# Decays, scans and keys of the next chunk made within the current one, and merged sample-row transfers, in a hybrid decoder step on one Trainium2 core

**Profile.** One profiled execution on the slowest core, in us unless ns is written; L12 is line 12 of the kernel. 1 busy time (PEld: TensorE's weight loads), 2 busy tenths in 40 slices (PEclk: granted clock), 3 DMA queues, 4 the chain that ended last, 5 costly groups with the idle time before them and its releaser, 6 DMA issues.

```text
span 3114.0 us, 55619 instructions
## 1 busy us (share of the span) xinstructions
PE 2704.2 (87%) x21122; PEld 2601.3 (84%) x21122; DVE 1321.1 (42%) x2586; ACT 927.7 (30%) x1703; POOL 1086.7 (35%) x829
## 2 busy tenths in 40 slices
PE   3999799889987587999979997999898866879996
PEld 3999789869987477999979997898698866879995
DVE  4059567413453543132231794653234544422223
ACT  3222243212332322233332223332223323223331
POOL 2434233643321222343333342347333222124431
PEclk9999899999998688999989998999999987889998
DMA  3434433563522513433334344236444242143332
GB/s 137 117 104 115 149 81 89 173 194 107 191 76 73 149 48 84 114 83 80 79 103 122 99 113 142 79 105 208 148 142 144 75 124 94 45 131 84 85 78 82
DMA packets 178054, 346.41 MB, mean 111 GB/s; under 512 B 20736, under 2 KB 37904, under 8 KB 172864
## 3 DMA queue, kind: packets, MB, share of 16 engines
q1 hardware_dynamic: 153728, 285.44, 33.1%
q10 hardware_dynamic: 17856, 33.02, 2.8%
q0 software_dynamic: 6272, 25.17, 2.4%
HBM read 294.42 MB, written 49.14 MB: 110 GB/s over the span
## 4 chain that ended last, share of the span: by engine, by line
PE 55%; DVE 24%; DMA 6%; issue 4%; DVEq 4%; ACT 3%; SPq 2%; POOL 1%; ACTq 0%; POOLq 0%
PE gp L1019 41%; DMA raw<-in_w_in 3%; DVE sl L1825 3%; DVE sl L1823 3%; DVE sl L1826 2%; DVE gcs L1903 2%; DVEq L1902 1%; DVE sl L1752 1%; PE pCD L1229 1%; PE pCD L1205 1%; PE pCD L1412 1%; PE pAB L1412 1%; DVE xl L1461 1%; PE pCD L1354 1%; DVE sl L1603 1%
## 5 line engine op out<-in xcount | busy, mean ns | idle before, releaser
L659 POOL TENSOR_TENSOR wl<-raw,wh 128x512 fp32r<-128x512 f32 x752 | 1011.4, 1351 | 1882.6 <-ACT wh L725 1665.8
L1019 PE MATMUL gp<-xh,wh 128*128 128x260 f32 x6016 | 1270.7, 293 | 213.3 <-POOL wl L659 90.8
L1019 PE MATMUL gp<-xl,wh 128*128 128x260 f32 x6016 | 1234.2, 287 | 0.0
L1019 PE MATMUL gp<-xh,wl 128*128 128x260 f32 x6016 | 1233.5, 287 | 0.0
L1019 PEld LDWEIGHTS gp<-xh,wh 128*128 128x128 f32 x6016 | 956.4, 194 | 237.2 <-issue 84.9
L1019 PEld LDWEIGHTS gp<-xl,wh 128*128 128x128 f32 x6016 | 952.2, 194 | 0.0
L1019 PEld LDWEIGHTS gp<-xh,wl 128*128 128x128 f32 x6016 | 951.2, 193 | 0.0
L725 ACT ACTIVATE wh<-raw 128x512 fp32r<-128x512 f32 x752 | 465.1, 628 | 1288.8 <-PE gp L1019 1088.0
L2033 DVE TENSOR_TENSOR h<-h,gp 128x520 f32 (+1 forms) x32 | 22.3, 696 | 160.8 <-PE gp L1019 160.8
L1823 DVE MAX8 sl<-sl 40x8 f32<-40x1025 f32 x64 | 78.2, 1221 | 19.7 <-DMA sl<-tmp_scores 9.6
L2052 DVE TENSOR_TENSOR ub<-pAB,ub 128x520 f32<-128x520 f32 x16 | 11.2, 700 | 176.6 <-ACT ub L994 176.6
(11 more groups left out here) (360 smaller groups left out, 2278.3 us busy)
## 6 DMA issues: line engine op xcount, KB each, us to landing
raw<-in_w_in SPq DMA_DIRECT2D x496, 256.0 KB, 3.0
raw<-in_w_out SPq DMA_DIRECT2D x128, 256.0 KB, 2.9
raw<-in_w_gate SPq DMA_DIRECT2D x128, 256.0 KB, 2.9
out_u<-ub ACTq DMA_DIRECT2D x124, 260.0 KB, 2.1
sl<-out_u SPq DMA_DIRECT2D x28, 1040.0 KB, 7.8
sl<-tmp_usr SPq DMA_DIRECT2D x24, 256.0 KB, 8.4
h<-in_x SPq DMA_DIRECT2D x4, 1040.0 KB, 8.4
tmp_mix<-sl SPq DMA_DIRECT2D x4, 1040.0 KB, 4.6
```

What stands on the lines that cost most here:

```text
L659: pool.tensor_tensor(wl[s][:, :, :], raw[s][:, :, :], wh[s][:, :, :].bitcast(F32), ALU.subtract)\
L1019: last = pe.matmul(gp[q][:, j, 0:HALF], w[s][:, k, :], x[:, k0 + k, j, :], start=(start and k == 0 and w is wh and x is xh), stop=(stop an ...
```

**Timings so far.**

| | us |
|---|---|
| median of 3 runs (lowest to highest) | 3125.25 (3120.48 to 3129.84) |
| the profiled execution, its own time | 3115.79 |
| its span, first to last instruction | 3114.0 |
| PE busy in the span | 2704.2 (87%) |
| DVE, ACT, POOL busy | 1321.1, 927.7, 1086.7 |
| mean granted TensorE clock | 0.936 of full |

**Reference program.**

```
A: sparse softmax attention over the top keys picked by an indexer
B: retention, fixed decay per head, chunks of 128
C: mLSTM, exp input gate, sigmoid forget gate, running-max stabiliser, chunks of 128
D: GLA, data-dependent decay per key element, chunks of 128
h = h + concat(A, B, C, D gated by silu(z)) @ w_out
h = h + sigmoid(h @ ple_gw) * (pl @ ple_w)
```

```
mLSTM:  b = cumsum(f);  dlog[t,s] = b[t] - b[s] + i[s]  (s <= t);  m_inter = b + m
        m_t = max(m_inter, max_s dlog);  wts = exp(dlog - m_t);  sc = exp(m_inter - m_t)
        num = (q k^T * wts) v + sc * (q C);   den = max(|dot|, exp(-m_t));   h = num / den
        C, n, m are carried to the next chunk
GLA:    b = cumsum(a);  att[t,s] = sum_d q[t,d] k[s,d] exp(b[t,d] - b[s,d])  (s <= t)
        o = att v + (q exp(b)) S;   S = exp(b_last) S + (k exp(b_last - b))^T v
```

**Patch.**

**The plan.** The k-blocks are dealt out anew for M and G, see the first lines of the diff. The sums become: M.kq stays at 868; M3.out falls from 966 to 962, Ms.num stays at 992; G.logit and the point before G0.in stay at 1008 and 1022; G3.out falls from 1100 to 1090, Gs.state from 1120 to 1114, and the last 6 come after the samples' step.

**mLSTM loop.** `scans(0)` on DVE and `gates(0)` on ACT stand ahead of the loop. Within chunk c, DVE does `scans(c+1)` right after it has finished "ready", and ACT does `gates(c+1)` after "M.more", ahead of the square root. The gate rows have two buffers (`gc2`). PE waits for "gated" of chunk c-1 before it begins chunk c.

**GLA loop.** `scans`, `decays` and `scaled` of chunk 0 stand ahead of the loop. Within chunk c, DVE does `scans(c+1)` after masking, ACT `decays(c+1)` after its copies for chunk c, DVE `scaled(c+1)` after normalising chunk c and ahead of gating it. The decay of the state is first copied to `gcs`, since `tA` is overwritten. There is a new stretch of fill, "G.z", behind the turning of chunks 0 to 2.

**Sample rows.** The scratch `kq` is stored as two blocks `(x b d)`, the gates as `(x b a)` in elements of 4 bytes, and the `m_o` rows go to a scratch of their own. So `q32`, `k32`, `o32` and `c32` are one transfer each instead of four, and 8 transfers replace 20.

```diff
-    PLAN += [(f"M{_c}.in", 2), (f"M{_c}.more", 5), (f"M{_c}.out", 13), (f"M{_c}.z", 6 if _c < 3 else 0)]
-PLAN += [("Ms.num", 30), ("Ms.normed", 0), ("in end", KQ * IN_ITEMS), ("G.logit", 16)]
+    PLAN += [(f"M{_c}.in", 3), (f"M{_c}.more", 6), (f"M{_c}.out", 13), (f"M{_c}.z", 2 if _c < 3 else 0)]
+PLAN += [("Ms.num", 30), ("Ms.normed", 0), ("in end", KQ * IN_ITEMS), ("G.logit", 16), ("G.ready", 14)]
 for _c in range(T // C):
-    PLAN += [(f"G{_c}.ready", 14), (f"G{_c}.in", 2), (f"G{_c}.out", 7)]
+    PLAN += [(f"G{_c}.in", 3), (f"G{_c}.out", 8), (f"G{_c}.z", 8 if _c < 3 else 0)]
...
-                sp.dma_start(flat(0).rearrange("p (b n) -> p b n", b=B), ins["kq"][L, :, 0:256].partition_broadcast(P)).then_inc(mlstm_rows_landed, 16)
-                sp.dma_start(flat(2).rearrange("p (b n) -> p b n", b=B), ins["kq"][L, :, 256:512].partition_broadcast(P)).then_inc(mlstm_rows_landed, 16)
+                for i, where in ((0, q32), (1, k32)):
+                    sp.dma_start(flat(2 * i).rearrange("p (b n) -> p b n", b=B), kq_rows[L, i].partition_broadcast(P)).then_inc(mlstm_rows_landed, 16)
+                    sp.dma_start(where, kq_rows[L, i].rearrange("b (a d) -> (b a) d", a=H)).then_inc(mlstm_rows_landed, 16)
+                sp.dma_start(o32, mo_rows[L].rearrange("b (a v) -> (b a) v", a=H)).then_inc(mlstm_rows_landed, 16)
...
-                for a in range(H):
-                    rows = slice(a, H * B, H)
-                    sp.dma_start(q32[rows], ins["kq"][L, :, DK * a:DK * a + DK]).then_inc(mlstm_rows_landed, 16)
...
+                sp.dma_start(c32[:, 0:3], gate_rows[L].rearrange("x b a -> (b a) x"), allow_slow_non_contiguous=True).then_inc(mlstm_rows_landed, 16)
...
                     cuts.upto(f"M{c}.more")
+                    if c < NCH - 1:
+                        gates(c + 1)
                     root(L, f"M{c}", f"M{c}")
...
                     cuts.upto(f"G{c}.in")
+                    if c < NCH - 1:
+                        decays(c + 1)
                     root(L, f"G{c}", f"G{c}")
                     cuts.upto(f"G{c}.out")
+                    cuts.upto(f"G{c}.z")
...
                                                 pA[:, 0:256].rearrange("p (k t) -> p k t", k=2), ALU.mult).then_inc(dve_done, dve_at.step(f"M{c}.ready"))
+                    if c < NCH - 1:
+                        scans(c + 1)
...
                     last.then_inc(dve_done, dve_at.step(f"G{c}.masked"))
+                    if c < NCH - 1:
+                        scans(c + 1)
                     adds.upto(f"G{c}.in")
...
                     norm(L, f"G{c}", pD, False)
                     adds.upto(f"G{c}.out")
+                    if c < NCH - 1:
+                        scaled(c + 1)
                     gated(L, f"G{c}", slot[2], c)
+                    adds.upto(f"G{c}.z")
```

More of the change, by code:

```diff
@@ L232, in trunk @@
         gs = sb("gs", [P, 5, B])
-        gb = sb("gb", [P, 3, H, B])
+        gb = sb("gb", [P, 3, B, H])
         m0 = sb("m0", [P, B])
@@ L795, in mlstm, with gates @@
                 cuts.upto("M.kq")
-                for c in range(NCH):
+                def gates(c):
+                    gc = gc2[:, c % 2]
                     act.wait_ge(dve_done, dve_at.at(L, f"M{c}.scan"))
@@ L800, in mlstm @@
                     act.activation(gc[0:H, 6], gc[0:H, 3], ACT.Exp, scale=-1.0).then_inc(act_done, act_at.step(f"M{c}.exp"))
+                gates(0)
+                for c in range(NCH):
                     act.wait_ge(pe_done, pe_at.at(L, f"M{c}.in"))
@@ L828, in gla, with decays @@
                 cuts.upto("G.logit")
-                for c in range(NCH):
+                def decays(c):
                     b = lambda k, n=C: tA[:, k * C:k * C + n]
@@ L842, in gla @@
                     last.then_inc(act_done, act_at.step(f"G{c}.exp"))
-                    cuts.upto(f"G{c}.ready")
+                decays(0)
+                cuts.upto("G.ready")
+                for c in range(NCH):
                     act.wait_ge(pe_done, pe_at.at(L, f"G{c}.in"))
@@ L1134, in mlstm @@
                         pe.wait_ge(dve_done, dve_at.at(L, "M.kq"))
+                    else:
+                        pe.wait_ge(dve_done, dve_at.at(L, f"M{c - 1}.gated"))
                     for a in range(4):
@@ L1191, in gla @@
                 tiles.upto("G.logit")
+                tiles.upto("G.ready")
                 for c in range(NCH):
                     j, x = cols(c)
-                    tiles.upto(f"G{c}.ready")
                     pe.wait_ge(dve_done, dve_at.at(L, f"G{c}.ready"))
+                    if c:
+                        pe.wait_ge(dve_done, dve_at.at(L, f"G{c - 1}.gated"))
                     for a in range(4):
@@ L1214, in gla @@
                     turn_heads(L, f"G{c}")
+                    tiles.upto(f"G{c}.z")
                 sample_out(L, "Gs", 4)
@@ L1611, in mlstm, with scans @@
                 dve.tensor_scalar(y[:, 2:4], y[:, 2:4], DK ** -0.5, None, ALU.mult).then_inc(dve_done, dve_at.step("M.kq"))
-                for c in range(NCH):
+                def scans(c):
                     j, x = cols(c)
+                    row = lambda i: gc2[0:H, c % 2, i]
                     dve.drain()
@@ L1624, in mlstm @@
                     dve.tensor_copy(ms[0:H, c + 1:c + 2], row(3)[:, C - 1:C]).then_inc(dve_done, dve_at.step(f"M{c}.scan"))
+                scans(0)
+                for c in range(NCH):
+                    j, x = cols(c)
+                    dve.drain()
                     dve.wait_ge(pe_done, pe_at.at(L, f"M{c}.in"))
@@ L1731, in gla, with scans @@
                 dve.tensor_scalar(t, t, 1.0 / 16.0, None, ALU.mult).then_inc(dve_done, dve_at.step("G.decay"))
-                for c in range(NCH):
+                two = lambda ap: ap.rearrange("p (k t) -> p k t", k=2)
+                def scans(c):
                     j, x = cols(c)
@@ L1744, in gla, with scaled @@
                     last.then_inc(dve_done, dve_at.step(f"G{c}.bq"))
+                def scaled(c):
+                    j, x = cols(c)
                     dve.wait_ge(act_done, act_at.at(L, f"G{c}.exp"))
-                    two = lambda ap: ap.rearrange("p (k t) -> p k t", k=2)
+                    dve.tensor_copy(gcs[:, 2 * (c % 2):2 * (c % 2) + 2], tA[:, 256 + C - 1:512:C])
                     dve.scalar_tensor_tensor(two(qs), q[:, 0:2, j, x], DK ** -0.5, two(tB[:, 256:512]), ALU.mult, ALU.mult)
@@ L1753, in gla @@
                     last.then_inc(dve_done, dve_at.step(f"G{c}.ready"))
-                    adds.upto(f"G{c}.ready")
+                scans(0)
+                scaled(0)
+                adds.upto("G.ready")
+                for c in range(NCH):
                     dve.wait_ge(pe_done, pe_at.at(L, f"G{c}.in"))
```

26 lines of the change are left out of this document (13 added, 13 removed).

**Estimate beforehand.** PE's work, busy in 87% of the span, was taken as the floor, so only idle and low-clock time could be won. Terms summed to 24.9 us a layer, 50 for both: 3125.25 - 50 = 3075 us, range 3056 to 3105.

**Outcome.** The kernel now needs 1.7% less time.

The changed kernel takes 3070.4 us (median of four runs, 3062.8 to 3078.4) against 3126.1 us before: ratio 0.983, 95% interval 0.981 to 0.986, about 52 us less. Its profiled execution took 3078.4 us (span 3076.6), at the high side of its runs, as that of before was at the low side, so the two traces differ by 37 us only.

A forecast was written before the change was run, and what follows sets the result against it.

The forecast's parts named there:

- the likeliest case: The forecast itself: all terms together, 3065 to 3090 us, given a chance of 0.60.
- (a): mLSTM loop: exponentials made ahead of time remove PE's waits for them except chunk 0's; 2.2 us gained.
- (b): mLSTM loop: the new plan has PE need weights (wl) later in two chunks; 2.9 us gained.
- (c): Four k-blocks fewer up to M3.out, done in the samples' idle time instead; 2.9 us gained.
- (d): mLSTM samples: fewer transfers let the states arrive earlier; 6.5 us gained, bounds 4.0 and 8.3.
- My own sign: Samples' transfers: the forecast is wrong if rows land no earlier than 11 us behind the broadcasts' issue.
- transfers stay bound by their data: Rival, samples' transfers: earlier issue gains little, (d) is only 2 us; total 3084 us, chance 0.12.
- (e): GLA loop: PE's three waits after chunk 0's shrink from 15.5 to 3 us; 12.5 us gained.
- (f): GLA loop: less work at the low clock after waits; 4.5 us gained, bounds 1 and 8.
- (g): Given back: 4.3 us from fewer k-blocks in GLA samples' wait, 2.3 us from last six blocks and a cold start.
- The slower rival, by the clock: Rival, M and G: closer small matmuls keep PE at 1.2 GHz for longer; 3145 us, chance 0.03.
- The wait behind the keys: Rival, GLA loop: PE waits for DVE's gating after slow keys; (e) and (f) give 3 us; 3103 us, chance 0.15.

The follow-up runs named there:

- e3: The kernel before with only the mLSTM loop's part of the change, including its plan line; 3099 us, ratio 0.993.
- e8: The kernel before with only the mLSTM plan line changed, its code as before; 3132 us, ratio 1.004.
- e1: The kernel before with only the transfer part of the change; 3117 us, ratio 0.999.
- e5: The changed kernel with the samples' gates stored and loaded as before, 11 row loads; 3057 us, ratio 0.980.
- e6: The changed kernel with keys and queries (kq) stored and loaded as before, gates in the new 4-byte form; 3069 us, ratio 0.985.
- e12: The kernel before with only the samples' gates stored as 96 single values and read in that order; 3133 us, ratio 1.004.
- e9: e5 with the load of the states issued ahead of SP's wait for the kq store; 3054 us, ratio 0.979.
- e2: The kernel before with both loops' parts of the change, transfers as before; 3066 us, ratio 0.982.
- e4: The kernel before with only the GLA loop's part of the change, including its plan lines; 3090 us, ratio 0.990.
- e7: The kernel before with the mLSTM part's code alone, its plan line as before; 3102 us, ratio 0.995.
- e11: e5 with the scaled queries of the next GLA chunk computed seven times instead of once; 3095 us, ratio 0.991.
- e10: e5 with 6 instead of 8 k-blocks behind each GLA chunk, Gs.state raised from 24 to 30; 3056 us, ratio 0.979.

**Why the prediction was right, and where its steps were wrong.**

The forecast of 3075 us was right: measured 3070, in the range, and the likeliest case was the one that came. But it came in part by luck, out of a sum with two terms wrong in opposite directions: 6.5 us a layer for the transfers that did not come, and 5.1 us of clock in the mLSTM loop that I had put at nothing. Point by point, per layer:

- (a) Waits for exponentials, 2.2 us: right. The earlier trace rows had 4.7 and 4.0, after has 1.8 and 2.4. The count of table loads that I gave was wrong, the difference right: the traces show 104 and 106.
- (b) `wl` in the loop, 2.9 us: right in size (3.2). The four waits of layer 0 were 6.3 us together and are 3.1 in e3. But its cause was told too simply; without (a) the same plan line is a loss (e8).
- (c) Four k-blocks into the samples: 2.9 us leave the loop, and 0.7 come back (63.1 against 62.4 us), net 2.2. With the long `wl` wait still at 14 us there was room for them, as I had asked.
- (d) Fewer transfers, 6.5 us: **this is the step that failed**, at its bounds of 4.0 to 8.3 too (the lower one should have been 4.8 by its own numbers, 1012.29 less 1007.5). Measured 0: e1 has 62.6 us in the stretch against 62.4 before. My own sign was met: the rows land 15.9 us behind the first broadcast's issue (983.22 to ACT's sigmoid at 999.17), where I had named 11 as the mark of an error. I counted issues and weighed bytes, and read the new store of gates as one transfer for one. The issue part came (6.5 us nearer to the store), and so did the start of DVE's work once the gates' store was the old one (15.7 against 22.3 us, e5). What I left out is that the diff cuts the store into 96 single values ahead of the broadcasts on the same queue: 4.0 to 7 us a layer, by e5, e6 and e12. The rival "transfers stay bound by their data" had the size nearly right, 2 us, for a wrong reason: at 377 to 417 GB/s the data is not the bound, and in e9, with all three megabytes issued early, the last small load ends the wait. The same holds for the Trainium skill's figure of 1 MB in 6.15 us in "DMA: Bandwidth & Descriptors", Bandwidth: it gave 0 for (d), and 0 was measured, but the section measures loads that GpSimd issues, and the rate here, with SP issuing, is well above it (1 MB in 2.5 to 2.8 us at 417 and 377 GB/s).
- (d) had a second flaw: even in e5 a start 6.6 us earlier makes the stretch only 3.9 us shorter, since DVE's passes over the states then stand among POOL's weight cuts and become slower: DVE is busy 31.8 and 31.3 us in that stretch of e5, against 28.4 to 29.5 in e2 and e3, see below.
- (e) GLA waits, 15.5 to 3 us: measured 2.2 in either layer (0.7 and 1.4 to 1.5), 13.3 gained in layer 0 against 12.5.
- (f) GLA clock, 4.5 us: PE's busy time in the third window falls from 118.9 (before, e1, e3) to 115.4 (after, e2, e4), 3.5 us; with e5, e6 and e9 it is 114.5, 4.4 us. In the four chunks alone the granted clock was 0.91 and 0.93 in after against 0.87 in layer 0 of before, just above the 0.90 that I had set as the mark.
- (g) Given back: the samples' wait grew by 3.5 (14.3 to 17.8) and 4.9 us (14.1 to 19.0), forecast 4.3; the wait at the end by 1.0, forecast 2.3.
- Missing: the clock in the mLSTM loop, 5.1 us a layer, which e7 puts to the code part. I had costed the clock only in GLA, where the window showed it, and not looked at the same column for the mLSTM loop, which had 0.92 and 0.95.

In sum, by the stretches of a layer: the mLSTM loop gained 13.0 us instead of 8.0, G 11.9 (194.5 to 182.6) instead of 10.4, and the samples' stretch lost 1.3 (62.4 to 63.7), where it was to win 6.5: 23.6 us a layer, 47 in all, against a forecast of 24.9 and 50. The measured 52 us (45 to 59 by the interval) fits both. The slower rival, by the clock, was wrong in sign: in both loops the clock rose. The wait behind the keys did not come, but it was close. DVE's keys of chunks 1 and 2 took 1.35 us and those of chunk 3 2.44, not 5.65: no weight cut of POOL stood beside the first two, while before 5.0 of the 5.65 us did. Gating of chunk 0 ends at 1107.38, and PE comes to the transposes only at 1109.6; one chunk later it is 1131.15 against 1132.44, so 1.3 us are spare. Ahead of chunk 3 it is 1156.42 against 1156.66, 0.2 us, and so in layer 1 and in e2, e4 and e5. DVE between chunks 0 and 1:

```profile
1105.42 1.35 DVE L1782 TENSOR_TENSOR sl<-sl 128x64 f32<-128x64 f32 x5
1106.70 0.68 DVE L1513 TENSOR_TENSOR sl<-pCD,sl 128x512 f32<-128x512 f32 x1
1107.30 0.68 DVE L1470 TENSOR_TENSOR h<-h,gp 128x520 f32<-128x520 f32 x1
```

With 3 to 4 us more on DVE (e11) the rival's waits are there. That slow keys alone would bring them was not run.

**What to carry to other kernels.**

When a change merges small DMAs, look at what each one's pieces become, not only at the count of issues: a tiny store that falls apart into single elements delays the megabytes queued behind it, and can eat all that the merging gives. A table of fill and the code it fills around are one change; the fill may be moved only after the work that it hid has gone from the path. And when short waits between small matmuls go, count the clock beside them: in the mLSTM loop it was as much again as the waits, in the mean of six loops each.

**What the runs showed of the hardware.**

The store of 96 single 4-byte values (384 bytes) kept the queue at 0 to 99 GB/s for 8 to 10 us behind the next broadcast's issue (after and e12, layer 0); the same 384 bytes in 12 pieces let the broadcast flow at 377 GB/s 2 us behind its issue (e5). All four kernels with the new store (after, e1, e6, e12) show it in both layers, the steady flow beginning 7 to 9 us behind the issue; in the other ten it begins within 3 us.

DVE's passes over 128x2048 values take 2.29 us or about 3.3, in the same kernel. In before:

```profile
1019.50 3.38 DVE L1683 TENSOR_TENSOR sl<-sl,gb 128x2048 f32<-128x2048 f32 x1
...
1022.96 2.29 DVE L1686 TENSOR_TENSOR sl<-sl,ut 128x2048 f32<-128x2048 f32 x1
...
1026.52 3.30 DVE L1690 TENSOR_TENSOR sl<-sl 128x2048 f32<-128x2048 f32 x1
...
1031.09 2.29 DVE L1693 TENSOR_TENSOR sl<-sl 128x2048 f32<-128x2048 f32 x1
```

and POOL in the same time (three cuts in each row; a cut alone takes 1.26 us):

```profile
1014.91 5.82 POOL L659 TENSOR_TENSOR wl<-raw,wh 128x512 fp32r<-128x512 f32 x3 [0.46 <-issue]
...
1024.74 6.20 POOL L659 TENSOR_TENSOR wl<-raw,wh 128x512 fp32r<-128x512 f32 x3 [4.01 <-ACT wh L725]
```

A pass is long when it starts while a cut is under way, as at 1019.50 and 1026.52, and takes 2.29 us when none is. In all 14 traces its length is then 2.15 us and what is left of that cut (2.6 to 3.4 us in all). A cut that comes under a pass pays for it: the one from 1017.38 takes 3.36 us. Standing beside each other is not enough to make a pass long, as a pair of e1 shows, where the pass came 0.05 us before the cut and only the cut was held up:

```profile
1018.14 2.29 DVE L1682 TENSOR_TENSOR sl<-sl,gb 128x2048 f32<-128x2048 f32 x1 [21.82 <-DMA sl<-in_s_c]
1018.19 3.38 POOL L659 TENSOR_TENSOR wl<-raw,wh 128x512 fp32r<-128x512 f32 x1 [0.43 <-issue]
```

The Trainium skill says in "SBUF — State Buffer", Who interferes with whom, that a DVE instruction with two inputs in SBUF contends with a GpSimd instruction that reads SBUF; the trace agrees, at up to 1.1 us per pass and 2.1 us per cut. In the changed kernel and in e5, where weights come earlier, nearly all passes are of the long kind, and DVE's busy time in the samples' stretch is 31.6 and 31.8 us against 29.4.

The mLSTM loop of one and the same code (before, e1, e4, e12) took 124.0 to 132.2 us in different executions and layers, with the granted clock between 0.88 and 0.96; the new one (after, e2, e3, e5, e6, e9, e10, e11) 113.0 to 120.0, with 0.92 to 0.97. The means of all eight and all sixteen loops are 128.8 and 115.8, again 13.0 apart. A single pair of traces would have put 6.8 or 13.6 us to this loop, depending on the layer.
